# Gate and up products of a mixture-of-experts loop as two separate accumulations

## What was changed

The gate and the up products become two runs of 32 calls with 192 columns each, first all of gate (j = 0), then all of up (j = 1). Each run waits for its own slot alone, and ends with its own signal, so `gu_psum` counts four for a pass where it counted two. The gate slot is refilled after the first signal, the up slot after the second; ScalarE waits for the second.

```diff
                 for h in range(2):
                     for s in range(3 * h, 3 * h + 3):
-                        sp.wait_ge(S["gu_psum"] if s % 3 < 2 else S["ye_psum"], before * 2 + (h + 1))
+                        if s % 3 < 2:
+                            sp.wait_ge(S["gu_psum"], before * 4 + (2 * h + s % 3 + 1))
+                        else:
+                            sp.wait_ge(S["ye_psum"], before * 2 + (h + 1))
                         load(s, it * 2 + h)
...
-                a.wait_ge(S["gu_psum"], n * 2 + (h + 1))
+                a.wait_ge(S["gu_psum"], n * 4 + (2 * h + 2))
                 a.activation(silu_g, PS[:, 2 * h + 1, 0:192], ACT.Silu).then_inc(S["silu_ready"], 1)
...
                 for j in range(2):
                     pe.wait_ge(w_full[3 * h + j], n * 16 + (16 * used[3 * h + j] + 16))
-                for c in range(KD):
-                    for gg in range(4):
-                        o = FE * c + 192 * gg
-                        last = mm(PS[32 * gg:32 * gg + 32, 2 * h + 1, 0:384], xTe[:, h, c, :],
-                                  slots[:, 3 * h:3 * h + 2, o:o + 192], start=c == 0, stop=c == KD - 1, skip_group_check=True)
-                last.then_inc(S["gu_psum"], 1)
+                    for c in range(KD):
+                        for gg in range(4):
+                            o = FE * c + 192 * gg
+                            last = mm(PS[32 * gg:32 * gg + 32, 2 * h + 1, 192 * j:192 * j + 192], xTe[:, h, c, :],
+                                      slots[:, 3 * h + j, o:o + 192], start=c == 0 and j == 0, stop=c == KD - 1, skip_group_check=True)
+                    last.then_inc(S["gu_psum"], 1)
```

## What the kernel has to compute

```python
D_MODEL, SEQ, N_EXPERTS, TOP_K, D_EXPERT = 1024, 256, 32, 2, 768

def hier_moe(h, w_group, w_router, w_gate, w_up, w_down):
    ...                                   # route: two experts and their weights for each token
    def expert_block(args):
        xb, e = args
        return (jax.nn.silu(xb @ w_gate[e]) * (xb @ w_up[e])) @ w_down[e]
    ...                                   # weigh the experts' rows and add them up by token

def reference(...):
    x = first_block(...)                  # attention and convolution, then x + gt2 * hier_moe(hx2), rms_norm
    return second_block(x, ...)           # retention and stick-breaking attention, then a dense FFN
```

## Where the time went without the edit

| what | before |
|---|---|
| median of 3 runs | 1695.16 us |
| profiled execution, own time | 1695.44 us |
| its span in the trace | 1693.6 us |
| TensorE busy (matmul) | 1342.3 us, 79% |
| TensorE weight loads busy | 831.5 us, 49% |
| VectorE, ScalarE, GpSimd busy | 278.2, 201.7, 50.1 us |
| mean granted TensorE clock | 0.907 of full |
| DMA | 448.81 MB, mean 265 GB/s over the span |
| gate/up products (L1498), 2048 records | 232.8 us busy, 199.2 us idle before them |
| down products (L1506), 1536 records | 89.5 us busy, 47.2 us idle before them |

### Its profile

The page is one execution under the profiler, slowest core; times in us unless marked ns, Lnnn a source line. Parts: engine busy times, 40 slices in busy tenths (PEclk is TensorE's granted clock), DMA queues, the critical chain, the costliest instruction groups (busy, mean ns, idle before and its releaser), DMA issues.

```text
span 1693.6 us, 21319 instructions
## 1 busy us (share of the span) xinstructions
PE 1342.3 (79%) x9498; PEld 831.5 (49%) x9498; DVE 278.2 (16%) x670; ACT 201.7 (12%) x351; POOL 50.1 (3%) x87
## 2 busy tenths in 40 slices
PE   3986787655566665655555799999999999999998
PEld 3675543222222222222222566788544587788843
DVE  1313342111111111111111212213111100200001
ACT  3201211000000000000000122310001200100000
POOL 2101010000000000000000100000000000000000
PEclk9988898888888877877778899999999999999999
DMA  9698336999999999999999632243334244444441
GB/s 323 228 293 342 152 122 264 433 427 434 430 430 434 427 432 432 428 433 430 431 433 427 257 118 100 100 150 130 109 110 149 100 149 149 149 149 149 149 149 50
DMA packets 97284, 448.81 MB, mean 265 GB/s; under 512 B 3997, under 2 KB 35905, under 8 KB 84817
## 3 DMA queue, kind: packets, MB, share of 16 engines
q1 hardware_dynamic: 93952, 439.10, 65.3%
q10 hardware_dynamic: 1552, 5.84, 0.9%
q0 software_dynamic: 1728, 3.11, 0.6%
HBM read 446.97 MB, written 1.06 MB: 265 GB/s over the span
## 4 chain that ended last, share of the span: by engine, by line
issue 89%; DMA 4%; PE 4%; POOL 1%; SPq 1%; POOLq 1%; DVE 0%; DVEq 0%; ACT 0%
DMA mem<-in_w_mod 2%; PE PS L1337 2%; PE PS L1316 2%; DMA mem<-in_w_in 1%; SPq L357 1%; DMA mod_rows<-mem 1%; PE PS L1276 1%; SPq L362 0%; POOL mem L448 0%; POOLq L473 0%; POOL mem L491 0%; POOLq L471 0%; POOL mem L474 0%; POOLq L480 0%; POOLq L447 0%
## 5 line engine op out<-in xcount | busy, mean ns | idle before, releaser
L1498 PE MATMUL PS<-mem 128*32 128x384 f32 x2048 | 232.8, 622 | 199.2 <-DMA mem<-in_w_up 196.7
L1498 PEld LDWEIGHTS PS<-mem 128*32 128x32 f32 x2048 | 74.5, 137 | 350.7 <-DMA mem<-in_w_up 210.7
L1538 PE MATMUL PS<-mem 128*128 128x256 f32 (+1 forms) x768 | 174.3, 387 | 0.8 <-DVE mem L1074 0.8
L1538 PEld LDWEIGHTS PS<-mem 128*128 128x128 f32 x768 | 146.1, 191 | 25.4 <-DVE mem L1074 1.2
L1260 PE MATMUL PS<-mem 128*128 128x512 f32 x320 | 139.4, 593 | 1.0 <-DVE mem L1165 1.0
L1808 PE MATMUL PS<-mem 128*128 128x256 f32 x640 | 138.3, 379 | 0.0
L1808 PEld LDWEIGHTS PS<-mem 128*128 128x128 f32 x640 | 121.5, 190 | 16.5
L1506 PE MATMUL PS<-mem 128*32 128x256 f32 x1536 | 89.5, 381 | 47.2 <-DVE mem L1043 47.2
L1260 PEld LDWEIGHTS PS<-mem 128*128 128x128 f32 x320 | 60.2, 190 | 75.2 <-issue 73.5
L1506 PEld LDWEIGHTS PS<-mem 128*32 128x32 f32 x1536 | 47.5, 110 | 96.1 <-DVE mem L1043 34.1
L1041 DVE TENSOR_TENSOR mem<-mem,PS 128x192 f32<-128x192 f32 x32 | 11.3, 354 | 429.4 <-ACT mem L643 429.4
(11 more groups left out here) (299 smaller groups left out, 1098.6 us busy)
## 6 DMA issues: line engine op xcount, KB each, us to landing
mem<-in_w_gate SPq DMA_DIRECT2D x32, 3072.0 KB, 28.6
mem<-in_w_up SPq DMA_DIRECT2D x32, 3072.0 KB, 35.5
mem<-in_w_down SPq DMA_DIRECT2D x32, 3072.0 KB, 39.1
mem<-in_w_in SPq DMA_DIRECT2D x26, 2048.0 KB, 7.8
mem<-in_w_mod SPq DMA_DIRECT2D x12, 2048.0 KB, 17.8
mem<-in_w_ffn_in SPq DMA_DIRECT2D x22, 1024.0 KB, 7.2
mem<-in_w_ffn_out SPq DMA_DIRECT2D x5, 2048.0 KB, 7.9
mem<-in_w_ret_out SPq DMA_DIRECT2D x4, 2048.0 KB, 8.1
```

What stands on the lines that cost most here:

```text
L1498: last = mm(PS[32 * gg:32 * gg + 32, 2 * h + 1, 0:384], xTe[:, h, c, :], slots[:, 3 * h:3 * h + 2, o:o + 192], start=c == 0, stop=c == KD ...
L1538: last = mm(PS[:, bank, off:off + n], w[:, c, col:col + P], rhs(c), start=c == 0, stop=c == KD - 1, skip_group_check=True)
```

## Forecast, written ahead of the run

The prediction took the weight stream, not TensorE, to bound the loop. Its terms, 2.5 us at the start and 2.4 us at the end, sum to 4.9 us less, giving 1690.3 us, between 1687.8 and 1694.2.

## Timing with the edit

Change in run time: -0.21%.

The changed kernel takes 1690.87 us (median of 20 runs) where the kernel before takes 1694.18 us (median of 20 runs taken with them). The ratio is 0.9979, with a 95% interval from 0.997 to 0.9988: about 3.3 us less, between 2.0 and 5.1. The profiled execution of the changed kernel took 1691.35 us, its span 1689.5 us.

The account below looks back on a forecast made before the run.

Parts of the forecast that it names:

- In the steady stretch nothing is gained: Inside the expert loop: the DMA queue is already full at 431 GB/s, so handing gate back earlier gains nothing.
- The start gives 2.5 us: Start of the weight stream: the first refill goes out 2.5 us sooner, and the saturated stream carries that to its end.
- The last expert gives 2.4 us: End of the stream: with gate done beforehand, the landing of the down weights decides the down product's start; 2.4 us saved.
- the sum: Whole kernel: 2.5 us from the start plus 2.4 us from the last expert, 4.9 us less.
- The rival, a time that is not faster: Last down and combining products at low clock, 2.8 + 1.2 us; slower stream, 1.3 us; about 1695.6 us; slower: 0.07.
- The first of the three: Last down product: idle time between shorter pieces keeps TensorE at its low clock, adding 2.8 us.

## Looking back

### Why the prediction was right about the cause, and where a term was mis-sized

The main cause: the first hand-back. All six weight slots are full when the expert loop starts, and the DMA queue stands still until TensorE gives one back. The change gives the first one back after half of the first gate/up product, 3.03 us after its first record and no longer 5.59 us. From there on the queue is saturated, so the last weights land that much sooner: `up` of the last expert 657.18 us after the first record instead of 659.44. With everything kept but the gate slot handed back only after both halves, as before, that landing went back to 659.97 us and the time to 0.9998 of before (0.9987 to 1.001); with the early hand-back kept, but gate multiplied only after `up` had landed, it stayed at 657.10 us, and the time was 0.9975 of before (0.9964 to 0.9987). Both were measured on one chip. So by the traces 2.26 us of the 3.3 us measured are the start's; that the rest came from the last expert is not shown.

Point by point:

- In the steady stretch nothing is gained: right. 431 GB/s and a DMA share of 1.00 between 300 and 900 us in both kernels. Refilling gate earlier only let its request stand longer in the queue: from issue to landing 28.7 us at the median before, 39.6 us after.
- The start gives 2.5 us, as the first refill goes out after half of the first product: right. The first refill comes 2.56 us sooner, and 2.26 us of that are there at the last landing. A half was put at 2.9 us; it takes 2.8 us.
- The last expert gives 2.4 us, as its down product no longer waits for the gate/up product but for its own weights: this is the term that was mis-sized. The wait was right; it starts 2.33 us sooner after the landing of the last `up`. But the sum took it at its old 2.80 us. In the first trace of the changed kernel it took 4.25 us at a low clock, and from that landing to VectorE's first addition behind the loop 0.89 us of the gain was left (13.40 us where it was 14.29). In a second trace of the same kernel it took 2.80 us, and the stretch was 11.86 us, 2.43 us shorter than in the kernel before. The old length was taken from one expert besides, and a long one, as the readings over all experts below show.
- The rival, a time that is not faster, had a low clock in the last down product, the same in the combining product behind it, and a slower stream. The first of the three came true in part (1.45 us of the 2.8 put down for it); the combining product stayed at 1.15 us and the stream at 431 GB/s.
- The sum was 4.9 us. The times say 3.3 us (2.0 to 5.1), and in a second comparison 3.9 us (1.5 to 6.4); the two traces of the changed kernel, each against the one of the kernel before, say 3.15 and 5.01 us. That the time itself came so near the forecast (1690.87 us for 1690.3) is partly luck: the kernel before took 1694.18 us beside it, 1.0 us less than the 1695.16 us that the forecast started from, and this covered most of the 1.6 us missing from the gain.

Why the clock falls is seen in the first trace of the changed kernel, by stretch around the last expert (TensorE busy us first, then weight loads and the other engines; the granted clock is the third number from the end):

```profile
916.00:920.00 4.00, 3.04 (x71) 2.39 (x64) 0.45 (x1) 0.00 (x0) 0.00 (x0) 1.00 1.00 430
920.00:922.00 2.00, 0.00 (x0) 0.00 (x0) 0.00 (x0) 0.00 (x0) 0.00 (x0) 0.93 1.06 455
922.00:924.00 2.00, 0.65 (x10) 0.41 (x14) 0.00 (x0) 0.00 (x0) 0.00 (x0) 0.50 1.03 442
...
928.00:930.00 2.00, 0.68 (x12) 0.03 (x4) 0.80 (x2) 0.33 (x1) 0.00 (x0) 0.87 0.88 336
930.00:932.00 2.00, 1.24 (x24) 0.81 (x28) 0.07 (x1) 0.00 (x0) 0.00 (x0) 0.99 1.04 383
932.00:934.00 2.00, 2.00 (x28) 0.94 (x20) 0.00 (x0) 0.00 (x0) 0.00 (x0) 0.50 1.06 389
```

The gate half ends, TensorE sits idle for 3.7 us, and the clock goes to 0.50 of full (1.2 instead of 2.4 GHz). It comes back at the end of the up half; after another 2.1 us of idle time the down product starts at full clock, and loses it while it runs. In the kernel before, the two products stood together with 1.5 us between them, and all 32 down products ran at 2.80 us. The length of the gap alone does not decide. In the second trace of the changed kernel the last down product came after 1.96 us of idle time and kept the full clock to its end:

```profile
932.00:934.00 2.00, 1.64 (x32) 0.72 (x24) 0.30 (x1) 0.00 (x0) 0.00 (x0) 1.00 1.05 386
```

In a trace with gate handed back late it came after 3.22 us and kept it too, at 2.80 us. What decides where the fall lies is not shown.

Over the whole loop the page of the profile shows the loss, in the row of the down products of the changed kernel:

```profile
L1509 PE MATMUL PS<-mem 128*32 128x256 f32 x1536 | 129.7, 506 | 88.7 <-DMA mem<-in_w_down 84.3
```

129.7 us for 32 experts are 4.05 us each, where it was 89.5 / 32 = 2.80. With the idle time filled by products that nothing reads, the granted clock was 1.00 through the loop, and all 32 down products took 2.80 us: it is the idle time that costs the clock. The Trainium skill's page "TensorE: Matmul & The Clock Gate" (section "Loop structure matters more than you think") says that a loop with a long wait for a DMA between its products runs them at the low clock; the trace agrees, with 0.50 after the 3.7 us.

What the last expert is worth on the average of executions is not settled. Read the same way for each expert of the loop that waited for `up`, from the landing of `up` to VectorE's scaling of the down product (L1045 before, L1048 now), it was 11.0 to 12.7 us before (mean 11.8) and is 10.2 to 12.8 us now (mean 11.6): a gain of 0.2 us on the average, and 1.6 us where the down product keeps its 2.80 us and waits only for its weights. The last expert of the kernel before, from which the 2.4 us were worked out, stood near the top of its range, at 12.60 us. With only the order of the work changed and the gate slot handed back late, the time was 0.9998 of before, between 2.2 us less and 1.7 us more. The times of the changed kernel and of the one where gate waits for `up` do not differ beyond their intervals.

### What to carry to other kernels

Where a saturated DMA stream sets the pace of a loop, handing buffers back sooner gains nothing inside it; look for the moments when the queue is empty, above all the first hand-back, and make the piece of work ahead of it small: it is worth its time once. The last buffer's chain is the other end, and there work that is done early pays only as far as the rest still runs at its old speed: splitting a burst of TensorE leaves gaps, and the product behind the gap may run at half the clock. Count stretches from an event of the loop itself where the parts around it vary from run to run by more than the change is worth.

### What the runs showed of the hardware that had not been expected

The granted clock fell while TensorE was busy, in the middle of a down product (0.99 from 930 to 932 us, 0.50 from 932 to 934 us), and not only ahead of one. The same kernel took 4.25 us for its last down product in one trace and 2.80 us in the next. Halving the columns of a product from 384 to 192, with twice the records, cost next to nothing at full clock: 5.41 us against 5.37 us.
